# Memory keys and values of a cross-attention by seven block products instead of eight

### What does this kernel compute?

```python
def mem_cross_attention(x, mem, wq, wk, wv, wo):
    q = (x @ wq).reshape(B_, S_, XA_HEADS, XA_DH)
    k = (mem @ wk).reshape(B_, M, XA_HEADS, XA_DH)      # mem 256 x 1024, wk 1024 x 1024
    v = (mem @ wv).reshape(B_, M, XA_HEADS, XA_DH)
    s = jnp.einsum('bshd,bmhd->bhsm', q, k) * (XA_DH ** -0.5)
    p = jax.nn.softmax(s, axis=-1)
    return jnp.einsum('bhsm,bmhd->bshd', p, v).reshape(B_, S_, D) @ wo
```

### Which lines change?

Memory and weights are split in two by two blocks: `memA[m][k]` is 128 memory tokens m by contraction half k, `wkB[k][n]` and `wvB[k][n]` contraction half k by 512 channels n. The eight block products of each matrix product are replaced by seven products of sums and differences of blocks (the Winograd form of Strassen's algorithm). Four sums of memory blocks (128 x 512 each) and four of key weight blocks (128 x 2048 each, in place) are made on GpSimd, four of value weight blocks on VectorE. The results are put together in SBUF: products that go to one block are copied by ScalarE, the others added by VectorE from PSUM, and blocks added to one another by GpSimd.

The order of the units, and the places where TensorE waits:

```diff
-    u += [("M32", "A"), ("X32", "D"), ("km0", "A"), ("M64", "A"), ("sc0_0", "D"), ("sc0_1", "D"), ("X64", "D")]
-    u += [("km1", "A"), ("sc1_0", "D"), ("sc1_1", "D"), ("aT0", "A")]
+    u += [("M32", "A"), ("kP1", "A"), ("X32", "D"), ("kP2", "D"), ("M64", "A"), ("sc0_0", "D"), ("sc0_1", "D"), ("X64", "D")]
+    u += [("kP3", "A"), ("kP5", "A"), ("sc1_0", "D"), ("sc1_1", "D"), ("aT0", "A")]
...
-    u += [("WS", "D"), ("sc3_0", "D"), ("sc3_1", "D"), ("km2", "A"), ("aT2", "A"), ("O1", "A")]
-    u += [("km3", "A"), ("aT3", "A"), ("vm0", "A"), ("OD0", "A"), ("OD1", "A"), ("vm1", "A")]
+    u += [("WS", "D"), ("sc3_0", "D"), ("sc3_1", "D"), ("kP7", "D"), ("kP6", "D"), ("aT2", "A"), ("O1", "A"), ("vP1", "A")]
+    u += [("kP4", "D"), ("aT3", "A"), ("vP3", "A"), ("vP5", "A"), ("OD0", "A"), ("OD1", "A"), ("vP2", "D"), ("vP6", "D")]
...
-    u += [("xs3", "D"), ("vm2", "A"), ("bT", "A"), ("pT0", "A"), ("pT1", "A"), ("vm3", "A"), ("pT2", "A"), ("oT0", "A")]
+    u += [("xs3", "D"), ("vP7", "D"), ("bT", "A"), ("pT0", "A"), ("vP4", "D"), ("pT1", "A"), ("pT2", "A"), ("oT0", "A")]
...
+            def key_product(name, a, b):
+                ps = begin(name)
+                for c in range(4):
+                    for k in range(4):
+                        last = pe.matmul(ps[:, c * P:(c + 1) * P], b[:, k, c * P:(c + 1) * P], a[:, k, :],
+                                         start=(k == 0), stop=(k == 3))
+                last.then_inc(unit_filled, 1)
+
+            def value_product(name, a, b):
+                ps = begin(name)
+                for k in range(4):
+                    last = pe.matmul(ps[:, :], a[:, k, :], b[:, k, :], start=(k == 0), stop=(k == 3))
+                last.then_inc(unit_filled, 1)
...
-            km_unit(1)
+            pe.wait_ge(mem_sums, 3)
+            key_product("kP3", memS4, wkB[1][1])
+            pe.wait_ge(wk_sums, 1)
+            key_product("kP5", memS1, wkB[0][0])
...
+            value_product("vP3", memS4, wvB[1][1])
+            pe.wait_ge(wv_sums, 1)
+            value_product("vP5", memS1, wvB[0][0])
...
             cross_scores(3)
-            vm_unit(2)
+            value_product("vP7", memS3, wvB[0][1])
...
             probs_T(0)
+            pe.wait_ge(wv_sums, 4)
+            value_product("vP4", memA[1][1], wvB[0][0])
+            used_up(2, "vP4")
             probs_T(1)
-            vm_unit(3)
-            used_up(2, "vm3")
             probs_T(2)
```

The sums on GpSimd (the first two of the weights) and on VectorE (the last of the weights, which stands ahead of the copies of the mixer's transposes, `mixT1`):

```diff
+            def combine_4(out, a, b, op, done):
+                for k in range(4):
+                    last = pool.tensor_tensor(out[:, k, :], a[:, k, :], b[:, k, :], op)
+                last.then_inc(done, 1)
...
+            pool.wait_ge(unit_filled, UNIT_AT["kP1"] + 1)
+            combine_4(wkB[0][0], wkB[0][1], wkB[0][0], ALU.subtract, wk_sums)
+            pool.drain()
+            combine_4(wkB[0][1], wkB[1][1], wkB[0][1], ALU.subtract, wk_sums)
...
+            dve.wait_ge(vm_copied, 1)
+            tt(vC[0][0], vC[0][0], filled("vP2")[:, :], ALU.add).then_inc(dve_emptied, 1)
+            tt(vC[1][0], vC[1][0], filled("vP6")[:, :], ALU.add).then_inc(dve_emptied, 1)
+            dve.wait_ge(unit_filled, UNIT_AT["vP5"] + 1)
+            tt(wvB[0][0], wvB[1][1], wvB[1][0], ALU.subtract).then_inc(wv_sums, 1)
```

More of the change, by code:

```diff
@@ L332, in trunk_kernel, with quarter @@
         assert at[0] <= 710
+        def quarter(mem3d, m, n, width):
+            return mem3d[:, 4 * m:4 * m + 4, n * width:(n + 1) * width]
+        memA = [[quarter(memT, k, m, P) for k in range(2)] for m in range(2)]
+        memS1, memS2, memS4 = (conv_out[:, 512 * i:512 * (i + 1)].rearrange("p (k t) -> p k t", k=4) for i in range(3))
+        memS3 = memA[1][0]
+        wkB = [[slots[(7 + k) % SLOTS][:, :, n * HALF:(n + 1) * HALF] for n in range(2)] for k in range(2)]
+        wvB = [[slots[(11 + k) % SLOTS][:, :, n * HALF:(n + 1) * HALF] for n in range(2)] for k in range(2)]
+        kC = [[quarter(km3, n, m, P) for n in range(2)] for m in range(2)]
+        vC = [[vm3[:, m, n * HALF:(n + 1) * HALF] for n in range(2)] for m in range(2)]
         LOW_HIGH = [(slice(64 * i, 64 * i + 32), slice(64 * i + 32, 64 * i + 64)) for i in range(2)]
@@ L438, in trunk_kernel @@
         mix_ready = sem("mix_ready")
+        mem_sums, wk_sums, wv_sums = sem("mem_sums"), sem("wk_sums"), sem("wv_sums")
+        km_added, vm_added, vm_copied = sem("km_added"), sem("vm_added"), sem("vm_copied")
         ln_ready = sem("ln_ready")
@@ L535, in _ @@
             sp.wait_ge(mix_ready, 4)
+            sp.wait_ge(unit_filled, UNIT_AT["vP6"] + 1)
             load_role(G0, 1, odd=True)
@@ L669, in _ @@
             last.then_inc(diag_ready, 1)
+            def combine_4(out, a, b, op, done):
+                for k in range(4):
+                    last = pool.tensor_tensor(out[:, k, :], a[:, k, :], b[:, k, :], op)
+                last.then_inc(done, 1)
+            pool.wait_ge(x_init, 1)
+            pool.wait_ge(act_emptied, emptied("memT3")[1])
+            pool.tensor_tensor(memS1, memA[1][0], memA[1][1], ALU.add).then_inc(mem_sums, 1)
+            pool.drain()
+            pool.tensor_tensor(memS2, memS1, memA[0][0], ALU.subtract).then_inc(mem_sums, 1)
+            pool.drain()
+            pool.tensor_tensor(memS4, memA[0][1], memS2, ALU.subtract).then_inc(mem_sums, 1)
+            pool.tensor_tensor(memS3, memA[0][0], memA[1][0], ALU.subtract).then_inc(mem_sums, 1)
+            pool.wait_ge(unit_filled, UNIT_AT["kP1"] + 1)
+            combine_4(wkB[0][0], wkB[0][1], wkB[0][0], ALU.subtract, wk_sums)
+            pool.drain()
+            combine_4(wkB[0][1], wkB[1][1], wkB[0][1], ALU.subtract, wk_sums)
+            pool.wait_ge(unit_filled, UNIT_AT["kP3"] + 1)
+            combine_4(wkB[1][1], wkB[1][1], wkB[0][0], ALU.subtract, wk_sums)
+            pool.drain()
+            combine_4(wkB[1][0], wkB[1][1], wkB[1][0], ALU.subtract, wk_sums)
+            pool.wait_ge(act_emptied, emptied("kP5")[1])
+            pool.tensor_tensor(kC[0][1], kC[0][1], kC[1][1], ALU.add)
+            pool.drain()
+            pool.tensor_tensor(kC[0][1], kC[0][1], kC[1][0], ALU.add).then_inc(km_added, 1)
+            pool.wait_ge(dve_emptied, emptied("kP6")[1])
+            pool.tensor_tensor(kC[1][1], kC[1][1], kC[1][0], ALU.add).then_inc(km_added, 1)
             def root(i, v):
@@ L674, in root @@
                 pool.tensor_tensor(v, v, minus_half[:, 0:v.shape[1]], ALU.pow).then_inc(var_out, 1)
-            for i in range(4):
-                root(i, rs16[:, 4 * i:4 * i + 4])
+            root(0, rs16[:, 0:4])
+            root(1, rs16[:, 4:8])
+            root(2, rs16[:, 8:12])
+            root(3, rs16[:, 12:16])
             pool.memset(y_sb, 0.0).then_inc(y_zero, 1)
             pool.memset(gpad, 0.0).then_inc(y_zero, 1)
+            pool.wait_ge(mix_ready, 4)
+            pool.wait_ge(act_emptied, emptied("vP5")[1])
+            pool.tensor_tensor(vC[0][1], vC[0][1], vC[1][1], ALU.add)
+            pool.wait_ge(dve_emptied, emptied("vP6")[1])
+            pool.drain()
+            pool.tensor_tensor(vC[0][1], vC[0][1], vC[1][0], ALU.add)
+            pool.tensor_tensor(vC[1][1], vC[1][1], vC[1][0], ALU.add).then_inc(vm_added, 1)
             root(4, rstd)
@@ L806, in _ @@
             empty("dv1", dv3[:, 1, :])
[L808 to L812, removed]
             def empty_T(name, i, dst, gains=None):
@@ L851, in _ @@
             last.then_inc(act_emptied, 1)
-            empty_km(0)
+            empty("kP1", kC[1][0], as3(4))
             empty("M64", M1[64:128, :, 0:64], lambda ps: ps[64:128, :].rearrange("p (g s) -> p g s", g=PAIRS))
@@ L855, in _ @@
             diff_exp(0, 1)
-            empty_km(1)
+            empty("kP3", kC[0][1], as3(4))
+            empty("kP5", kC[1][1], as3(4))
             empty_aT(0)
@@ L867, in _ @@
             diff_exp(2, 1)
-            empty_km(2)
             empty_aT(2)
@@ L872, in _ @@
             diff_exp(3, 1)
-            empty_km(3)
+            empty("vP1", vC[0][0])
             empty_aT(3)
+            act.wait_ge(unit_filled, UNIT_AT["aT3"] + 1)
+            act.wait_ge(act_emptied, emptied("vP1")[1])
+            act.activation(vC[1][0], vC[0][0], ACT.Copy).then_inc(vm_copied, 1)
             load_gains("ln1")
-            empty_vm(0)
+            empty("vP3", vC[0][1])
+            empty("vP5", vC[1][1])
             empty_head_out("OD0", od_sb[:, 0:512], 2, 0, 512)
             empty_head_out("OD1", od_sb[:, 512:1024], 3, 1, 512)
-            empty_vm(1)
             act.wait_ge(mix_ready, 2)
@@ L919, in _ @@
             act.dma_start(ranks, d["consts"][0:N_EXPERTS, K_RANK:K_END]).then_inc(ld_rank, 16)
-            empty_vm(2)
             empty("bT", ebias)
@@ L923, in _ @@
             empty_pT(1)
-            empty_vm(3)
             empty_pT(2)
@@ L1244, in _ @@
             arrived(8)
-            bank_km0 = begin("km0")
-            km_part(bank_km0, 0, 0)
+            key_product("kP1", memA[0][0], wkB[0][0])
```

(53 more changed lines are left out.)

### Where does the old version spend its time?

The page is one execution under the profiler, slowest core; times in us unless marked ns, Lnnn a source line. Parts: engine busy times, 40 slices in busy tenths (PEclk is TensorE's granted clock), DMA queues, the critical chain, the costliest instruction groups (busy, mean ns, idle before and its releaser), DMA issues.

```text
span 1213.8 us, 19629 instructions
## 1 busy us (share of the span) xinstructions
PE 1058.9 (87%) x7607; PEld 488.7 (40%) x7608; DVE 315.2 (26%) x993; ACT 187.9 (15%) x434; POOL 24.3 (2%) x34
## 2 busy tenths in 40 slices
PE   9999999999879889989797979796969696978786
PEld 7776874964423333323232323232323232323232
DVE  1757433212412212222121212122112121212122
ACT  0221431120111111111010101111101010101012
POOL 0110010100000000000000000000000000000000
PEclk9999999999889999999898989898989898989898
DMA  9743240587799999999999999999999999999996
GB/s 349 278 165 139 71 173 9 209 339 328 302 430 431 427 432 430 433 431 433 431 432 432 432 431 432 432 427 437 424 438 431 431 432 431 431 430 431 431 425 281
DMA packets 34953, 446.40 MB, mean 368 GB/s; under 512 B 5920, under 2 KB 6384, under 8 KB 19184
## 3 DMA queue, kind: packets, MB, share of 16 engines
q1 hardware_dynamic: 31040, 442.30, 86.3%
q10 hardware_dynamic: 3888, 3.76, 0.9%
HBM read 445.00 MB, written 1.05 MB: 367 GB/s over the span
## 4 chain that ended last, share of the span: by engine, by line
PE 50%; DMA 41%; DVE 4%; issue 2%; DVEq 1%; ACTq 1%; ACT 1%; POOLq 0%; SPq 0%; POOL 0%; PEldq 0%
DMA main<-in_exp_w_down_dram 41%; PE bank L1585 12%; PE bank L1648 10%; PE bank L1021 5%; PE bank L1031 5%; PE bank L1415 2%; PE bank L1335 2%; PE bank L1487 2%; PE bank L1627 1%; PE bank L1104 1%; PE bank L1577 1%; ACTq L919 1%; DVEq L2166 1%; DVE kst L2172 1%; DVE main L2159 1%
## 5 line engine op out<-in xcount | busy, mean ns | idle before, releaser
L1585 PE MATMUL bank<-main 128*32 128x512 f32 x3008 | 360.7, 633 | 106.8 <-DMA main<-in_exp_w_up_dram 96.5
L1585 PEld LDWEIGHTS bank<-main 128*32 128x32 f32 x3008 | 112.6, 116 | 350.7 <-issue 345.4
L1648 PE MATMUL bank<-main,kst 128*32 128x512 f32 x1504 | 181.7, 598 | 30.9 <-DMA main<-in_exp_w_down_dram 18.9
L2159 DVE TENSOR_TENSOR main<-bank,main 128x256 f32<-128x256 f32 x94 | 39.6, 422 | 550.3 <-PE bank L1627 550.3
L1532 PE MATMUL bank<-main 64*128 64x512 f32 x384 | 95.6, 615 | 0.8 <-ACT main L969 0.8
L944 ACT ACTIVATE main<-bank 128x512 f32<-128x512 f32 x46 | 27.5, 598 | 418.5 <-PE bank L1585 418.1
L1648 PEld LDWEIGHTS bank<-main,kst 128*32 128x32 f32 x1504 | 40.4, 109 | 105.0 <-issue 79.2
L1031 PE MATMUL bank<-main 128*128 128x512 f32 x176 | 77.0, 593 | 0.0
L1021 PE MATMUL bank<-main 128*128 128x256 f32 x288 | 63.5, 380 | 0.0
L1021 PEld LDWEIGHTS bank<-main 128*128 128x128 f32 x288 | 54.3, 190 | 7.6 <-issue 0.3
L1487 PE MATMUL bank<-main,kst 128*32 128x256 f32 x752 | 53.0, 394 | 2.0 <-DVE kst L2063 2.0
(11 more groups left out here) (325 smaller groups left out, 768.0 us busy)
## 6 DMA issues: line engine op xcount, KB each, us to landing
main<-in_exp_w_up_dram SPq DMA_DIRECT2D x28, 4096.0 KB, 33.3
main<-in_exp_w_down_dram SPq DMA_DIRECT2D x28, 4096.0 KB, 38.6
main<-in_exp_w_gate_dram SPq DMA_DIRECT2D x36, 2048.0 KB, 26.0
main<-in_exp_w_gate_dram SPq DMA_DIRECT2D x14, 4096.0 KB, 40.8
main<-in_exp_w_up_dram SPq DMA_DIRECT2D x7, 2048.0 KB, 14.8
main<-in_exp_w_down_dram SPq DMA_DIRECT2D x7, 2048.0 KB, 13.8
main<-in_w_in_dram SPq DMA_DIRECT2D x5, 2048.0 KB, 22.9
main<-in_w_in_dram SPq DMA_DIRECT2D x8, 512.0 KB, 9.8
```

The lines of the kernel that those rows point to most:

```text
L1585: last = pe.matmul(gu_bank[at:at + CAP, :], xg_chunk(k), hidden, start=(k == 0), stop=(k == KC - 1))
L1648: last = pe.matmul(y_bank[at:at + CAP, :], hT[:, j, f, :], row(role, j)[:, h * HALF:(h + 1) * HALF], start=(f == 0 and pair == 0), stop=(f ...
L2159: return tt(dst, gT[:, :, w, :, :], b.unsqueeze(3).broadcast_to([P, 4, 2, CAP]), ALU.add)
```

### How long did it take before?

| what | before |
|---|---|
| time, median of 3 | 1212.0 us |
| span of the profiled execution | 1213.8 us |
| TensorE busy | 1058.9 us (87%) |
| VectorE, ScalarE, GpSimd busy | 315.2, 187.9, 24.3 us |
| chain that ended last, share by engine | TensorE 50%, DMA 41%, VectorE 4% |
| TensorE busy in 125 to 185 us, granted clock | 59.52 of 60 us, 1.00 |
| TensorE busy in 185 to 247 us, granted clock | 62.00 of 62 us, 1.00 |
| TensorE busy in 247 to 268 us, granted clock | 19.51 of 21 us, 1.00 |
| GpSimd, one product of two 128 x 512 tiles (L652) | 1.24 us |
| VectorE, one product of 128 x 512 (L1978) | 0.69 us |

### What was predicted before the run?

TensorE was taken to bound the kernel up to the last score, then ScalarE's queue and copies. About 1.5 us sooner, against 1.5 us low clock and 0.3 us VectorE sum, gave about +0.3 us: 1212.2 us expected, range 1209 to 1215.

### What happened to the run time?

Change in run time: +0.92%.

The kernel after took 1222.0 us (median of four runs, 1221.0 to 1229.0) against 1212.2 us (median of four): a ratio of 1.0092, 95% interval 1.0065 to 1.0118. It is slower by about 9.8 us. Its profiled execution has a span of 1219.6 us (time 1221.3 us).

The account below looks back on a forecast made before the run.

Parts of the forecast that it names:

- TensorE saves 6.9 us of work, and the saved time becomes idle: Key and value products: seven half units replace eight, 6.9 us less TensorE work, all falling after the last cross-attention score as idle time.
- Up to the last score the stretch stays as long as it was, since the sums are ready before their products: Memory transposes to last cross-attention score: twelve half units in both orders, sums ready in time, so no change in length.
- slow case: Softmax chain: GpSimd's long sums slow VectorE and the low clock lasts longer, some 3 us, 1215 us; chance of slower 0.24.
- The first cross output comes 1.5 us sooner, as ScalarE's 11.59 us issue stays what it is: After the last score: first cross-attention output waits for two ScalarE copies instead of five behind the 11.59 us issue, about 1.5 us sooner.
- The low clock after the idle stretch costs 1.5 us: After some 8 us of TensorE idle before the cross-attention outputs: about 3 us of work at half speed costs 1.5 us.
- VectorE's fourth value sum costs 0.3 us ahead of the output projection: VectorE's fourth weight sum stands ahead of its copy for the output projection and costs 0.3 us.

### Why was the prediction wrong?

It forecast no change (1212.2 us, 1209 to 1215); the kernel took 1222.0 us, 9.8 us longer than before. GpSimd's sums held up VectorE's softmax chain, and an earlier release of weight slots held up the load that the router waits for.

- *TensorE saves 6.9 us of work, and the saved time becomes idle.* Right. TensorE is busy 6.6 us less, and its wait ahead of the first cross-attention output grew from 1.2 to 8.7 us. Counted in half units (one of the seven block products is one, a key or value unit of before two), twelve stand ahead of the last score in both kernels, so the saved work lies behind it, where TensorE does not set the time. Hence no gain; the loss has two causes of its own.
- *Up to the last score the stretch stays as long as it was, since the sums are ready before their products.* This step failed, and with 4.6 us in the profile. The sums were ready: TensorE waited for none of them, and the twelve half units took 43.1 us, before 42.4 us. But while they were made, VectorE's softmax operations between SBUF tiles waited for GpSimd's current instruction to end: 1.22 instead of 0.17 us on two columns, 2.66 instead of 0.54 us for a pair on 128 and 256. TensorE waited 4.2 us for that chain, before 0.5 us. The prediction had this as its slow case, at 3 us together with the low clock; it priced GpSimd by when it is finished, not by whom it blocks. The cause is shown by cutting the same sums otherwise, with the value slots released late in each: up to the last score the kernel needed 129.5 us with pieces of 128 columns, 133.9 us with 512 and 138.6 us with 2048, and took 1215.3, 1218.5 and 1225.5 us in all (the single runs of the first two overlap). The key-weight sums left out, the mixer was 2.9 us shorter. GpSimd sums added to the kernel before, with nothing else, cost 2.2 us. The Trainium skill, page "SBUF — State Buffer", section "Who interferes with whom", states that VectorE and GpSimd share a port pair, that whoever starts first holds it for a whole instruction, and that VectorE's tensor-scalar operations and those with two SBUF inputs can want it while a reduction does not. The traces agree: with sums of 2048 columns three held-up operations end within 0.03 us of a GpSimd instruction of 4.5 us, and the reductions kept 0.29 and 0.41 us.
- *The first cross output comes 1.5 us sooner, as ScalarE's 11.59 us issue stays what it is.* This step failed, and the path with it: the output started 17.2 us after the last score on VectorE, before 16.6 us, and what ended last was the load of the router's weights, which the prediction had left out. The earlier end of the last value product also released two ring slots earlier, so two 2 MB expert loads were issued at 260.3 us, 5.5 us after the router's load of small rows on ScalarE's queue; before, 13 us after it. The router load took 25.3 instead of 16.2 us, ScalarE's issue stood 13.73 instead of 11.59 us, and the stretch from the last score to the router sums grew from 24.0 to 29.3 us. With the release alone put back to about its old place, the load took 14.8 us, the stretch 23.2 us and the kernel 1218.5 us: 3.5 us of the 9.8 came back. The first output then started 14.0 us after the last score on VectorE instead of 16.6 before, 2.6 us sooner; 1.0 us of that is a shorter issue on ScalarE's queue (10.56 us), so the term of 1.5 us was sound without the early release. The Trainium skill, page "DMA: Bandwidth & Descriptors", section "Queues, rings and completion order", states that each DMA engine takes the queues that have work in turn. No run here shows the turns themselves. What the rows show is that the router's load landed just after the core's DMA rate first fell under 270 GB/s: at 268.7 us in the kernel before (263 GB/s in 267 to 268 us), at 271.0 us with the late release (225 GB/s in 269 to 270 us), at 280.1 us in the kernel after (226 GB/s in 278 to 279 us, 39 GB/s in the next). That fits a small load that gets through only when the large ones run out; this is read from three profiles and not tested.
- *The low clock after the idle stretch costs 1.5 us.* The fall came, to 0.50 from 266 to 274 us, and the first outputs took 6.52 instead of 3.69 us. With the late release the clock fell as well: from the first output's start to the router-sum product TensorE took 9.2 us, before 7.4 us, so the fall cost 1.8 us and the term was about right. There the earlier start paid for it; in the kernel after it lay beside the wait for the router load.
- *VectorE's fourth value sum costs 0.3 us ahead of the output projection.* Not seen: from the mixer's transposes to the first residual the kernel before took 8.9 us and the kernel after 8.8 us.

Main causes, then: GpSimd's sums hold up VectorE's softmax chain (3.7 us more waiting of TensorE in a stretch that grew by 4.6 us), and the early release of the value slots holds up the router load (5.3 us in the profile; 1222.0 to 1218.5 us without it). Open is what separates the 1215.3 us of the kernel with late release and small pieces from 1211.9 us. Its mixer is still 1.3 us longer than before, but its profiled execution took 1211.8 us and other runs up to 1219.6 us. A profile shows one run, and no run was made to tell why they spread.

### What carries over to other kernels?

Work given to an idle engine is not free: ask which operations of the other engines it can hold up, and where those stand on the chain. If such work must run beside a chain of short operations, cut it into short instructions. And when a unit ends sooner, look at what its end releases: here bulk loads that started 5.5 instead of 12.8 us behind one small load delayed it by 9 us, and the next step waited for it.

### What was not expected of the hardware?

- A VectorE operation on two columns of 128 partitions, 0.17 us by itself, took 1.2 us beside GpSimd sums of 512 columns and up to 3.8 us beside sums of 2048 columns. A reciprocal on four columns between them kept 0.18 us, and operations that read PSUM kept 0.54 and 0.67 us.
- Cutting GpSimd's sums into four times as many instructions raised their busy time from 20.1 to 27.3 us and still shortened the stretch up to the last score from 133.9 to 129.5 us.
- The router's load of 128 KB took between 14.8 and 25.4 us, and ScalarE's next DMA issue stood for 10.6 to 13.7 us behind it, in which ScalarE emptied no bank.
- The stretch from the router sums to the first expert gather has one of two lengths, 36.4 to 36.6 or 38.8 to 39.0 us, whatever the edit, with TensorE's granted clock at 1.00 or fallen to 0.50. In the kernel before the fall came in 308 to 314 us, in which TensorE was busy all the time.
